# Delta rule: chunk q stored beside chunk 7-q, keys' sums of squares taken after the turn

## The edit

Each key, query and value tile is stored with its chunks in the order 0, 7, 1, 6, 2, 5, 3, 4, so that the two chunks that belong together are neighbours. SiLU does the reordering as it writes, in two instructions of 256 tokens, one for the forward and one for the backward half. One transpose of 128 columns then turns both chunks. For the keys, the products with ones are gone: ScalarE squares the turned tile and VectorE sums it along the features. The queries' sums stay with TensorE. Two counts of TensorE's jobs, S_DECAY and S_NORM, are 8 lower, as eight products are gone.

```diff
@@ -757,10 +757,18 @@
 
             return (0, n) if n < NCK // 2 else (1, NCK - 1 - n)
 
+        def key_sq(i):
+
+            return cst[:, i % 2, :].rearrange("p (q n) -> p q n", q=NT)
+
         def chunk(q, x):
 
             c = NCK - 1 - q if x else q
             return slice(c * CK, (c + 1) * CK)
+
+        def paired(q, x):
+
+            return slice((2 * q + x) * CK, (2 * q + x + 1) * CK)
 
         HX = [slice(0, CK), slice(CK, P)]
 
@@ -791,8 +799,8 @@
             return v.rearrange("p (h n) -> p h n", h=4)
 
 
-        S_DECAY = 191
-        S_NORM = 225
+        S_DECAY = 183
+        S_NORM = 217
 
         def reach(g, t):
 
@@ -972,13 +980,9 @@
                     m = tr(o[:, n * P:n * P + v.shape[0]], v, ident[0:v.shape[0], 0:v.shape[0]])
                 m.then_inc(s["full_" + r], 1)
 
-            def turn_chunks(v):
-
-                o = bank("s")
-                for q in range(NT):
-                    for x in range(2):
-                        m = mm(o[HX[x], q * P:(q + 1) * P], v[:, chunk(q, x)], ident, start=True, stop=True)
-                m.then_inc(s["full_s"], 1)
+            def turn_pairs(v):
+
+                turn("s", [v[:, q * P:(q + 1) * P] for q in range(NT)])
 
             def turn_features(v):
 
@@ -1124,7 +1128,7 @@
                 o = bank("v")
                 for h in range(NH):
                     for x in range(2):
-                        ck = chunk(q, x)
+                        ck = paired(q, x)
                         m = mm(o[HX[x], h * CK:(h + 1) * CK], kT[:, h, ck], qT[:, h, ck], start=True, stop=True)
                 m.then_inc(s["full_v"], 1)
 
@@ -1155,7 +1159,7 @@
                 o = bank(r)
                 for h in heads(hg):
                     for x in range(2):
-                        m = mm(o[HX[x], (h % 4) * HD:(h % 4 + 1) * HD], v[:, h, chunk(q, x)], state[:, x ^ g, h, :],
+                        m = mm(o[HX[x], (h % 4) * HD:(h % 4 + 1) * HD], v[:, h, paired(q, x)], state[:, x ^ g, h, :],
                                start=True, stop=True)
                 m.then_inc(s["full_" + r], 1)
 
@@ -1215,16 +1219,16 @@
                         used("v", dqkv)
 
                 i = j - 2
-                if 0 <= i < 16:
+                if 8 <= i < 16:
                     L.need(s["sq_ready"])
                     o = bank("s")
                     for q in range(NT):
                         for x in range(2):
-                            m = mm(o[HX[x], q:q + 1], csq[:, i % 2, chunk(q, x)], ones[:, 0:1], start=True, stop=True)
+                            m = mm(o[HX[x], q:q + 1], csq[:, i % 2, paired(q, x)], ones[:, 0:1], start=True, stop=True)
                     m.then_inc(s["full_s"], 1)
                 if 0 <= i < 8 or i >= 16:
                     pe.wait_ge(s["silu_ready"], i + 1)
-                    turn_chunks(kT[:, i, :] if i < 8 else cst[:, i % 2, :])
+                    turn_pairs(kT[:, i, :] if i < 8 else cst[:, i % 2, :])
                 if j == 23:
                     off_first(0)
                 if j == 24:
@@ -2126,10 +2130,13 @@
                     act.wait_ge(s["rk_in"], 2)
                     L.did(A(dn_rt[:, 1], dn_inv[:, 1], ACT.Sqrt), s["rk_out"])
                 i = j - 2
-                if 0 <= i < 16:
+                if 8 <= i < 16:
                     evict(dn_sum[:, i, :], NT, "sum_ready")
                 if 0 <= i < 8:
                     evict(ktok[:, :, i, :], SEQ, None)
+                    if i >= 2:
+                        act.wait_ge(s["key_summed"], i - 1)
+                    L.did(A(key_sq(i), ktok[:, :, i, :], ACT.Square), s["key_squared"])
                 if i >= 16:
                     evict(vtok[:, :, i - 16, :], SEQ, None)
                 if j in KK_AT:
@@ -2141,9 +2148,14 @@
                     off_second(0)
                 if j < 24:
                     L.need(s["conv_ready"])
+                    if j == 16:
+                        act.wait_ge(s["key_summed"], 8)
                     dst = kT[:, j, :] if j < 8 else qT[:, j - 8, :] if j < 16 else cst[:, j % 2, :]
-                    L.did(A(dst, conv[:, j % 2, :], ACT.Silu), s["silu_ready"])
-                if j < 16:
+                    ends = dst.rearrange("p (q x i) -> p x q i", x=2, i=CK)
+                    src = conv[:, j % 2, :].rearrange("p (x q i) -> p x q i", x=2, i=CK)
+                    L.go(A(ends[:, 0], src[:, 0], ACT.Silu))
+                    L.did(A(ends[:, 1, ::-1], src[:, 1], ACT.Silu), s["silu_ready"])
+                if 8 <= j < 16:
                     L.did(A(csq[:, j % 2, :], dst, ACT.Square), s["sq_ready"])
             act.wait_ge(s["mix_kept"], 16)
             phase(2)
@@ -2862,7 +2874,8 @@
 
             def inverse_norms(a_, c0, c1):
 
-                dve.wait_ge(s["sum_ready"], NH * (a_ + 1))
+                if a_:
+                    dve.wait_ge(s["sum_ready"], NH)
                 o = dn_inv[:, a_]
                 L.did(V.tensor_scalar(o, dn_sum[:, a_ * NH:(a_ + 1) * NH, :].rearrange("p n q -> p q n"), c0, None, ALU.add))
                 L.did(V.reciprocal(o, o), s["rk_in"] if c1 == 1.0 else None)
@@ -2926,6 +2939,9 @@
                     L.did(V.scalar_tensor_tensor(o[:, lo:hi], b[:, lo + m:hi + m], tap(j, k), o[:, lo:hi],
                                                  ALU.mult, ALU.add),
                           s["conv_ready"] if k == 4 else None, [s["free_v"]] if k == 4 else [])
+                if 2 <= j < 10:
+                    dve.wait_ge(s["key_squared"], j - 1)
+                    L.did(V.tensor_reduce(dn_sum[:, j - 2, :], key_sq(j - 2), AXX, ALU.add), s["key_summed"])
 
                 if j == 4:
                     L.did(V.transpose(inv_G.rearrange("p g r -> p (g r)"), co_G))
```

More of the change, by code:

```diff
@@ L598, in build @@
                 tte_ready tt_ready vb_ready r_ready vn_ready kdec_ready st_ready o_ready at_pre at_ready sum_ready qs_ready tap_ready rk_in rk_out bt_ready
-                part_ready term_ready mid_ready held_ready add_ready raw_ready corner_ready gate_ready term_q_ready""".split():
+                part_ready term_ready mid_ready held_ready add_ready raw_ready corner_ready gate_ready term_q_ready key_squared key_summed""".split():
             s[n] = sem(n)
```

## The computation

```python
def l2_norm(x):
    xf = x.astype(jnp.float32)
    return xf * lax.rsqrt(jnp.sum(xf * xf, axis=-1, keepdims=True) + EPS)
...
def chunk_gated_delta_rule(q, k, v, g, beta):
    B, H, S, DK = q.shape
    DV = v.shape[-1]
    n = S // CHUNK
    q = q.reshape(B, H, n, CHUNK, DK)
    k = k.reshape(B, H, n, CHUNK, DK)
...
def bidir_gated_deltanet(q, k, v, g, beta):
    flip = lambda t: jnp.flip(t, axis=2)
    o_f = chunk_gated_delta_rule(q, k, v, g[0], beta[0])
    o_b = flip(chunk_gated_delta_rule(flip(q), flip(k), flip(v), flip(g[1]), flip(beta[1])))
    return o_f + o_b
```

## Baseline

| what | value |
|---|---|
| median of 3 runs | 1451.22 us (1451.13 to 1451.55) |
| span of the profiled execution | 1452.2 us |
| TensorE busy over the span | 1385.5 us (95%) |
| VectorE busy over the span | 712.9 us (49%) |
| ScalarE busy over the span | 392.1 us (27%) |
| one 128x512 SiLU or Square of ScalarE in the stage | 0.63 us |
| one 128x512 TENSOR_REDUCE of VectorE, from PSUM, in an earlier stage | 0.69 us |
| granted TensorE clock, 345 to 520 us | 1.00 |

### Its profile

One profiled execution on the slowest core, in us unless ns is written; L12 is line 12 of the kernel. 1 busy time (PEld: TensorE's weight loads), 2 busy tenths in 40 slices (PEclk: granted clock), 3 DMA queues, 4 the chain that ended last, 5 costly groups with the idle time before them and its releaser, 6 DMA issues. The chain is left out here.

```text
span 1452.2 us, 21884 instructions
## 1 busy us (share of the span) xinstructions
PE 1385.5 (95%) x8426; PEld 954.0 (66%) x8426; DVE 712.9 (49%) x1259; ACT 392.1 (27%) x802; POOL 428.6 (30%) x321
## 2 busy tenths in 40 slices
PE   7999999999999989999999999999999989997886
PEld 5865556886454448877888878888877874332222
DVE  5262562124539987779543333551355463332225
ACT  3323564103343234332120022330354020000002
POOL 3411020720004617565373725133201013221110
PEclk9999999999999999999999999999999999999989
DMA  8225220122111213322514220232224868999996
GB/s 328 81 97 232 91 113 30 60 86 116 58 59 61 85 59 118 127 109 79 226 58 178 87 116 24 93 77 101 102 63 166 316 253 336 418 419 420 422 412 237
DMA packets 48438, 236.57 MB, mean 163 GB/s; under 512 B 12135, under 2 KB 13423, under 8 KB 27600
## 3 DMA queue, kind: packets, MB, share of 16 engines
q1 hardware_dynamic: 42720, 224.54, 39.8%
q0 software_dynamic: 5040, 8.27, 1.6%
q10 hardware_dynamic: 576, 2.36, 0.4%
HBM read 223.72 MB, written 21.51 MB: 169 GB/s over the span
## 5 line engine op out<-in xcount | busy, mean ns | idle before, releaser
L926 PE MATMUL psv<-arena 128*128 128x256 f32 x1648 | 361.1, 379 | 0.0
L926 PEld LDWEIGHTS psv<-arena 128*128 128x128 f32 x1648 | 313.0, 190 | 43.3 <-issue 1.0
L2694 DVE TENSOR_TENSOR arena<-arena,psv 128x512 f32<-128x512 f32 (+1 forms) x99 | 68.6, 693 | 275.1 <-PE psv L926 272.9
L888 PE MATMUL psv<-arena,wslot 128*128 128x512 f32 x384 | 170.7, 598 | 0.0
L1579 PE MATMUL pss<-arena 128*64 128x512 f32 x432 | 121.8, 634 | 15.6 <-DMA arena<-w_expert_in 14.9
L888 PEld LDWEIGHTS psv<-arena,wslot 128*128 128x128 f32 x384 | 71.2, 190 | 83.2 <-issue 82.9
L888 PE MATMUL pss<-arena 128*128 128x512 f32 (+1 forms) x256 | 106.1, 567 | 1.0 <-ACT arena L2057 1.0
L2926 DVE SCALAR_TENSOR_TENSOR arena<-psv,ccols,arena 128x510 f32<-128x510 f32 (+1 forms) x96 | 71.9, 749 | 50.0 <-ACT arena L2113 46.7
L926 PE MATMUL psv<-arena,wslot 128*128 128x256 f32 x384 | 86.3, 380 | 2.3 <-DVE arena L2694 1.3
L1579 PEld LDWEIGHTS pss<-arena 128*64 128x64 f32 x432 | 38.1, 145 | 70.7 <-issue 70.6
L1922 ACT ACTIVATE arena<-pss 128x512 f32<-128x512 f32 (+2 forms) x89 | 51.5, 579 | 112.8 <-PE pss L888 55.3
(11 more groups left out here) (425 smaller groups left out, 2070.5 us busy)
## 6 DMA issues: line engine op xcount, KB each, us to landing
wslot<-w_blocks SPq DMA_DIRECT2D x56, 1024.0 KB, 5.1
arena<-w_blocks SPq DMA_DIRECT2D x30, 1024.0 KB, 5.6
arena<-w_expert_out SPq DMA_DIRECT2D x29, 1024.0 KB, 25.2
arena<-w_expert_in SPq DMA_DIRECT2D x28, 1024.0 KB, 26.3
arena<-w_expert_in SPq DMA_DIRECT2D x28, 512.0 KB, 7.7
arena<-w_expert_in SPq DMA_DIRECT2D x6, 2048.0 KB, 24.6
y_dram<-arow SPq DMA_DIRECT2D x1, 4096.0 KB
arena<-c_pool SPq DMA_DIRECT2D x4, 1024.0 KB, 9.3
```

Of the source, the lines that this page charges most:

```text
L888: m = mm(o, l, r, start=(n == 0), stop=(n == len(pairs) - 1))
L926: m = mm(o[:, j * HALF_T:(j + 1) * HALF_T], l[:, c, j * P:(j + 1) * P], r[:, c, :], start=new and j == 0 and c == 0, stop=j == 1 and c == ...
L2694: L.did(V.tensor_tensor(o, x, y, ALU.add), *sig)
```

## On the chip

Faster: a run takes 0.62% less time than it did.

The changed kernel took 1442.46 us (1441.79 to 1443.94, 4 runs), the kernel before 1451.38 us beside it (1451.13 to 1452.52, 4 runs). The ratio is 0.9938, 95% interval 0.9926 to 0.9949: 8.9 us faster.

What follows compares the result with a forecast made beforehand. TensorE was taken to bound the first ten tiles, VectorE the rest from about 449 us. Sums 3.9 us plus key turns 1.0 us gave 4.9 us, taken as 4.6 us after joins: 1446.6 us, range 1444.3 to 1448.8.

Steps and rivals of the forecast that it cites:

- TensorE paces the key tiles, and VectorE the loop from about 449 us: Delta-rule preparation, 345 to 545 us: TensorE sets the pace in the first ten tiles, VectorE from about 449 us.
- Eight groups of key sums give 3.9 us: Key tiles: each removed group of sums holds TensorE for 0.49 us, so eight give 3.9 us.
- The turn gives 0.13 us, 1.0 us over eight keys, as a plain transpose turn costs 0.87 us: Key tiles: four full transposes replace eight half-wide products, TensorE held 0.87 instead of 1.00 us a turn.
- The pace of a key tile is 8.1 us: First ten tiles: TensorE's records stand back to back, one key tile every 8.1 us, 376.92 to 384.99 us.
- The value turns give nothing: Eight value turns, coming when VectorE sets the pace: cheaper turns there give about nothing.
- SiLU in two halves and the new handshake cost nothing: ScalarE's split SiLUs stay off the path; the slower case had SiLUs and handshake delay twelve taps, 3.6 us.
- A little is lost at joins: Between the stretches: a little of the 4.9 us may be lost, so 4.6 us was taken.

## Looking back

### Why the prediction was too small

The kernel became 8.9 us faster, where 4.6 us were forecast with a range down to 1444.3 us. The main cause of the measured outcome: in the key tiles, where TensorE sets the pace, each tile became 1.25 us shorter, 8.56 to 7.31 us, and VectorE's long stretch behind them started 9.5 us earlier. Of the 1.25 us the keys' sums, gone from TensorE, are 0.49, the turn by four transposes instead of half-wide products with the identity 0.56, and the projection beside them, which lost its half-wide neighbours, 0.20. The prediction's sum had only 0.13 us for the turn; with 0.56 it would have given 3.9 + 4.5 = 8.4 us at VectorE's stretch in place of 4.9.

- **TensorE paces the key tiles, and VectorE the loop from about 449 us.** Right. VectorE's stretch from tile 12 to tile 23 kept its length (87.2 and 87.1 us), and it moved as a whole.
- **Eight groups of key sums give 3.9 us.** Right. With the sums alone moved away from TensorE and the turn left half-wide, a tile fell from 8.56 to 8.09 us and VectorE reached tile 12 4.0 us earlier.
- **The turn gives 0.13 us, 1.0 us over eight keys, as a plain transpose turn costs 0.87 us.** This is the step that failed. The row it was read from, of an earlier stage (110.69 to 111.56 us), has eight records. I took them for one turn of four transposes, as a product of 32-bit numbers leaves two records. A transpose leaves one: that place of the kernel turns ten heads in groups of four, four and two, and the row of eight records holds the first eight heads, the row of two behind it the last two. So it was two turns, and one turn costs 0.44 us. That term is 0.56 us a tile and not 0.13. With the keys' sums back on TensorE a turn by transposes took 0.50 us, next to the half-wide sums. With full-wide products in the place of the transposes it took what I had priced by mistake: eight records, 0.89 us, and the tile 7.76 us instead of 7.31. So halving the number of half-wide instructions was indeed worth only about 0.1 us, and the transpose is worth the other 0.45 us.
- **Left out: the projection gets 0.20 us shorter.** It takes 7.07 us between two half-wide groups, 6.96 us with a half-wide group behind it only, and 6.87 us with none, also where the sums stay on TensorE but are full-wide. So the turn alone saves 0.54 us a tile and the moved sums alone 0.47, but both together 1.25 us: 0.24 us more than the sum, as only both together take the last half-wide group away. The Trainium skill, "TensorEngine Tiling (Array Packing)", section "Key Properties", says that "Changing tiling mode (not just tile) drains the TensorE". The traces show a price where 128x64 and 128x128 work meet, about 0.1 us for each edge of the projection; that TensorE is drained there, no run here shows.
- **The pace of a key tile is 8.1 us.** Wrong as stated, without harm to the sum: I measured from a turn to the next sums, which leaves one group out. Between equal points (367.88 to 376.43 us) it is 8.56 us.
- **The value turns give nothing.** Right: VectorE gained 0.13 us between tiles 12 and 23.
- **SiLU in two halves and the new handshake cost nothing.** Right for the pace. The two instructions take 0.42 and 0.40 us in place of one of 0.63 and overlap, so that the next one starts 0.75 us behind the first instead of 0.66, and after 440 us no convolution waited for a tap any more. VectorE waited 2.2 us in all for ScalarE's squares, in the part where it has idle time.
- **A little is lost at joins.** 0.3 us was allowed and 0.7 us was lost: the lead was 9.67 us at the last convolution and 8.94 us at the first weight transfer behind the delta rule. TensorE now waits 3.8 us for the last value tile, where it waited 1.1 us before, and its clock is low when the next stage begins. This is the view of stretches (length, TensorE busy, records, granted clock, DMA share, GB/s), first before, then after:

```profile
535.00:540.00 5.00, 3.92 (x74) 1.00 0.57 213
540.00:545.00 5.00, 2.42 (x56) 0.88 0.00 0
545.00:550.00 5.00, 5.00 (x70) 0.78 0.01 3
```

```profile
525.00:530.00 5.00, 1.19 (x6) 0.97 0.17 69
530.00:535.00 5.00, 2.48 (x40) 0.50 0.00 0
535.00:540.00 5.00, 5.00 (x48) 0.51 0.01 3
540.00:545.00 5.00, 5.00 (x123) 1.00 0.15 41
```

Before, the granted clock was 0.88 and then 0.78 of 2.4 GHz; after, it was 0.50 and 0.51, the level of 1.2 GHz, from 530 to 540 us, behind five us of which TensorE was busy for 1.19. TensorE's timeline shows the same products in these slices, first before, then after:

```profile
547.44 2.06 PE L1180 MATMUL psv<-arena 64*128 64x128 f32 x32
549.42 1.93 PE L1005 MATMUL pss<-wslot,csilu 128*32 128x256 f32 x32
```

```profile
538.31 2.81 PE L1184 MATMUL psv<-arena 64*128 64x128 f32 x32
541.05 1.93 PE L1009 MATMUL pss<-wslot,csilu 128*32 128x256 f32 x32
```

The 32 products of the first row hold TensorE for 1.98 us before and 2.74 us after, so 0.76 us of the lead goes here. From the 32x32 products ahead of them (541.09 and 531.44 us) to the second row the lead falls from 9.65 to 8.37 us, and about 0.4 us comes back right behind, where the kernel before waits for GpSimd and the new one doesn't. The other kernels go the same way (in brackets their two lowest clocks in slices of 5 us, in order of time). With full-wide products for the turn (0.50, then 0.65) the lead fell from 5.9 to 4.9 us, with the turn by transposes beside full-wide sums on TensorE (0.50, then 0.68) from 1.8 to 0.6 us, and with the turn alone (0.68, then 0.64) from 3.7 to 3.4 us. With the sums alone (0.99, then 0.67) it stayed, 4.0 and 4.1 us. No run held the clock up with all else equal, so that it is the reason for the whole loss is argued from these rows.

The profiled spans differ by 12.2 us, more than the medians' 8.9. The surplus arises behind 1390 us, at the end of the experts' part, which the change doesn't touch: a transfer at 1389.79 us before starts at 1380.51 after, 9.3 us earlier, and the one at 1424.60 starts at 1413.00, 11.6 us earlier. What makes it is open. Part of it is the choice of the executions: the profiled one after is the fastest of its four, and the span of 1452.2 us before is near the top of what the kernel before shows (1448.0 to 1452.4 us in 26 executions). So the medians' 8.9 us, and the leads of 8.9 to 9.3 us up to 1390 us, are what the change is worth.

### What to carry to other kernels

Count what one job leaves in the trace before you price it from a row: a grouped row can hold two jobs, and a transpose of 32-bit data leaves one record where a product leaves two, so turning by a transpose cost half of turning by a full-wide product with the identity here, 0.44 against 0.89 us. Where TensorE sets the pace, look at the neighbours of a half-wide group as well: taking the last one out of a loop shortens the untouched full-wide products beside it. Find the tile at which another engine takes over the pace: here the savings ahead of it moved everything behind it, and the eight cheaper turns after it were worth 0.13 us.

### What was not expected of the hardware

- Half-wide products are cheap in pairs. The turn by sixteen half-wide records held TensorE for 1.00 us, by eight full-wide ones 0.89 us: twice the records for an eighth more time.
- For products with a single column the half-wide form even wins: sixteen records in 0.49 to 0.56 us against eight full-wide ones in 0.81 us, where one weight load of 128 columns shows 192 ns and one of 64 columns 138 ns. That the load is the reason isn't shown. The load of a 32-bit transpose, also 128 columns, shows 140 ns.
- An edge between full-wide and half-wide work costs the neighbouring projection about 0.1 us: 6.87, 6.96 and 7.07 us with none, one and two such edges. The small groups pay too: where half-wide sums stand before a turn by transposes, they take 0.56 us instead of 0.49 and the turn 0.50 instead of 0.44.
